# Context norms and gated columns reordered around the latents' queries; the latents' convolution by quadrants of TensorE

**Trace summary.** One profiled execution on the slowest core, in us unless ns is written; L12 is line 12 of the kernel. 1 busy time (PEld: TensorE's weight loads), 2 busy tenths in 40 slices (PEclk: granted clock), 3 DMA queues, 4 the chain that ended last, 5 costly groups with the idle time before them and its releaser, 6 DMA issues.

```text
span 1350.9 us, 21428 instructions; the slowest of 8 cores (1335.7 to 1350.9 us)
## 1 busy us (share of the span) xinstructions
PE 1175.0 (87%) x7570; PEld 586.8 (43%) x7570; DVE 526.2 (39%) x1088; ACT 624.2 (46%) x1181; POOL 93.5 (7%) x178
## 2 busy tenths in 40 slices
PE   1589757988878999999899999968888799999995
PEld 0234424444445444444344454424445365555543
DVE  1222547671763353022256113355675421012248
ACT  2343657746777653211147449547495511221132
POOL 1000001000000000000111011101000011000000
PEclk9989968999889999999999999969887999999998
DMA  9829946563659444440567668536303054324413
GB/s 171 166 48 210 183 112 125 85 123 63 102 101 165 81 80 75 79 79 16 86 108 129 115 112 155 97 67 108 63 1 63 1 99 66 62 48 74 65 35 133
DMA packets 38008, 126.66 MB, mean 94 GB/s; under 512 B 7696, under 2 KB 10896, under 8 KB 31376
## 3 DMA queue, kind: packets, MB, share of 16 engines
q0 software_dynamic: 27104, 103.43, 45.7%
q1 hardware_dynamic: 10800, 21.85, 5.1%
HBM read 217.16 MB, written 11.53 MB: 169 GB/s over the span
## 4 chain that ended last, share of the span: by engine, by line
PE 69%; DMA 9%; DVE 9%; ACT 7%; issue 5%; DVEq 0%; ACTq 0%; SPq 0%; POOLq 0%
PE ps L399 37%; PE ps L504 14%; PE ps L467 5%; PE ps L405 3%; DMA v<-s_m 2%; DVE s_tdve L1423 2%; PE ps L705 2%; PE ps L394 2%; DMA s_ring<-modw 2%; DMA s_x<-xp 2%; DVE s_x L1425 1%; DVE s_tdve L1415 1%; PE ps L822 1%; DMA s_gnt<-gn 1%; DMA s_m<-xt 1%
## 5 line engine op out<-in xcount | busy, mean ns | idle before, releaser
L399 PE MATMUL ps<-s_h,s_ring 128*128 128x512 bf16 (+1 forms) x2736 | 567.8, 366 | 22.0 <-DMA s_ring<-w_in 9.6
L399 PEld LDWEIGHTS ps<-s_h,s_ring 128*128 128x128 bf16 x2736 | 266.8, 99 | 306.8 <-issue 41.6
L1590 DVE TENSOR_TENSOR s_r<-s_tact,ps 128x512 bf16<-128x512 f32 (+1 forms) x114 | 72.4, 636 | 364.1 <-PE ps L399 335.7
L504 PE MATMUL ps<-s_r,s_ring 128*128 128x512 bf16 (+1 forms) x912 | 187.3, 361 | 4.9 <-DMA s_ring<-w_down 4.3
L1113 ACT ACTIVATE s_tact<-ps 128x512 f32<-128x512 f32 (+1 forms) x132 | 73.8, 560 | 227.5 <-PE ps L399 227.3
L990 ACT ACTIVATE s_m<-ps 128x512 f32<-128x512 f32 (+2 forms) x128 | 70.6, 551 | 149.3 <-PE ps L504 74.4
L504 PEld LDWEIGHTS ps<-s_r,s_ring 128*128 128x128 bf16 x912 | 88.9, 98 | 95.4 <-issue 9.1
L394 PE MATMUL ps<-s_sqr,s_ones 128*128 128x512 bf16 (+1 forms) x200 | 71.3, 394 | 41.2 <-ACT s_sqr L968 39.9
L968 ACT ACTIVATE s_sqr<-s_m 128x512 bf16<-128x512 f32 (+1 forms) x104 | 60.5, 592 | 87.8 <-DVE s_m L1598 65.1
L467 PE MATMUL ps<-s_h,s_ring 128*128 128x512 bf16 (+1 forms) x384 | 86.8, 373 | 2.3 <-ACT s_m L990 1.1
L968 ACT ACTIVATE s_sqr<-s_x 128x512 bf16<-128x512 f32 (+1 forms) x96 | 56.5, 607 | 56.5 <-DVE s_x L1425 38.5
(11 more groups left out here) (129 smaller groups left out, 1057.4 us busy)
## 6 DMA issues: line engine op xcount, KB each, us to landing
s_ring<-w_gu POOLq DMA_DIRECT2D x66, 512.0 KB, 6.5
s_ring<-modw POOLq DMA_DIRECT2D x24, 1024.0 KB, 11.5
s_ring<-w_down POOLq DMA_DIRECT2D x48, 352.0 KB, 5.5
s_ring<-w_in POOLq DMA_DIRECT2D x10, 1024.0 KB, 9.5
s_ring<-w_out POOLq DMA_DIRECT2D x8, 1024.0 KB, 8.7
s_x<-xp SPq DMA_DIRECT2D x2, 2048.0 KB, 22.7
s_ring<-w_q POOLq DMA_DIRECT2D x4, 1024.0 KB, 9.6
yT<-s_x SPq DMA_DIRECT2D x16, 256.0 KB, 2.0
```

The lines of the kernel that those rows point to most:

```text
L399: m = e.matmul(out, wv[:, k, c0:c0 + 128], h[:, k, s0:s0 + W], start=k == 0, stop=k == 7)
L504: m = e.matmul(bk[:, 0:W], wv[:, j, :], hid(l, j, g, W), start=j == 0, stop=j == JH - 1)
L1590: e.tensor_tensor(hid(l, j, g, W), TA[ks][:, 0:W], PS[ku][:, 0:W], ALU.mult).then_inc(*DVE_DONE.mark(("hid", l, g, j), ("free", ku), ("fre ...
```

**Starting point.**

- time, median of 3: 1350.82 us
- the profiled execution: time / span of its slowest core: 1352.44 us / 1350.9 us
- spans of the 8 cores: 1335.7 to 1350.9 us
- granted TensorE clock, 8 cores: 0.946 to 0.954
- TensorE matmul busy: 1175.0 us, 87%
- ScalarE busy: 624.2 us, 46%
- VectorE busy: 526.2 us, 39%
- TensorE, full latent taps (L705), 124: 40.5 us
- TensorE, context taps (L601), 496 matmuls: 35.9 us

**Computes.**

```python
def conformer_conv(u, conv_w, conv_b, ln_g, ln_b):
    a, gt = jnp.split(u, 2, axis=-1)
    z = a * jax.nn.sigmoid(gt)
    z = lax.conv_general_dilated(z, conv_w, window_strides=(1,), padding=[(15, 15)],
                                 feature_group_count=CONV_CH) + conv_b
    return jax.nn.silu(layer_norm(z, ln_g, ln_b))

def mixer_conv_diff(h, p, layer, ctx_kv):
    proj = h @ w_in                       # gated columns u, then q, k, v
    conv_out = conformer_conv(u, ...)
    q, k = axial_rope(q), axial_rope(k)   # latents only; their keys also take the cached context
    o = diff_attention(q, k_all, v_all, lam)
    o = rms_norm(o, subln_g) * (1.0 - lam_init)
    return jnp.concatenate([conv_out, o], axis=-1) @ w_out

x = x + g1 * rms_norm(mixed, norm_g[1])
h = rms_norm(x, norm_g[2]) * (1 + sc2) + sh2
```

**Modification.** The latents' queries are projected before the gated columns. The first context projection comes next, then the gated columns with the first context group's norms (`na`) beside them, then the second context projection; the loop keeps only the second group's norms (`nb`). The pieces of the output projection are loaded three times instead of twice, and the modulation pieces stand at other turns. A latent tap becomes four 64x64 diagonals, each on 256 columns, two per bank (banks 3 and 6, before bank 3 alone); its result is copied out by ScalarE (lower half) and VectorE (upper half). Modulation, turned heads and norm sums in the loop share bank 7.

```diff
-    diag_t = sb("diag", [128, 2, 1024], BF16)
+    diag_t = sb("diag", [128, 4, 512], BF16)
...
-    for what in (4, 3, 0, 1, 2):
+    for what in (4, 3, 2):
         plan(("in", 2, what), 4096, win_d[what])
     plan_out(0, 0)
+    for what in (0, 1):
+        plan(("in", 2, what), 4096, win_d[what])
+    plan_out(0, 1)
     plan_mod(1, 0, 12)
     plan_gu(0, 0, 2, 0)
-    plan_out(0, 1)
+    plan_out(0, 2)
...
-    S0_MODS = (2, 5, 12, 22, 25, 32, 42, 45, 52, 62, 65, 72)
+    S0_MODS = (2, 13, 19, 23, 29, 33, 39, 43, 49, 53, 62, 72)
...
         out_a, out_b = mixed_out(0, 0, (0, 1, 2, 3, 4, 5), (7,)), mixed_out(0, 1, (0, 1, 2, 3, 4, 5), (6,))
+        na = norms(("m", 0, 0), ("b", 0, 0), 0, 512, (7,))
+        nb = norms(("m", 0, 1), ("b", 0, 1), 1, 512, (7,))
         pull(out_a, 9)
-        pull(out_b, 7)
+        pull(na, 1)
+        for i in range(2):
+            wv = piece(("in", 2, i), 512)
+            for cc in range(2):
+                c = 2 * i + cc
+                for t, W in ((0, 512), (1, 30)):
+                    hn, h = latent(t)
+                    ba = bank(("aS", t, c), (0, 1, 2, 3, 4, 5))
+                    h_proj(ba[:, 0:W], ("aS", t, c), wv, cc * 128, hn, h, 0, W)
+                    bg = bank(("gS", t, c), (0, 1, 2, 3, 4, 5))
+                    h_proj(bg[:, 0:W], ("gS", t, c), wv, 256 + cc * 128, hn, h, 0, W, ...)
+                pull(na, 3)
+        for c in range(7):
+            pull(out_b, 1)
+            pull(na, 1)
...
-                bk = bank(("conv", 2, c), (3,))
+                bks = [bank(("conv2", h, c), (3 + 3 * h,)) for h in range(2)]
...
                     for j in range(j0, j1):
-                        m = e.matmul(bk, DIAG[("diag", i)][:, (j - j0) * 128:(j - j0 + 1) * 128], zS[:, c, j:j + 512], start=j == 0, stop=j == 30)
+                        for h, q in ((0, 0), (1, 1), (0, 1), (1, 0)):
+                            ch = slice(h * 64, (h + 1) * 64)
+                            m = e.matmul(bks[h][q * 64:(q + 1) * 64, 0:256], dg[ch, j - j0, :], zS[ch, c, j + q * 256:j + q * 256 + 256], start=j == 0, stop=j == 30)
...
         s0_scores(0)
         pull(out_b, 2)
-        pull(na, 1)
+        pull(na, NORM_UNITS)
         pull(nb, 1)
         for u in range(80):
...
-                mod_piece(1, S0_MODS.index(u), (6,))
+                mod_piece(1, S0_MODS.index(u), (7,))
...
-            pull(both, 1)
+            pull(nb, 1)
             s0_out(u)
             if r == 6 and u >= 10:
-                turned(("O", 2, u // 10 - 1), (6,))
+                turned(("O", 2, u // 10 - 1), (7,))
...
+            for q in range(2):
+                e.activation(out=M[0:64, 2, c, q * 256:(q + 1) * 256], in_=PS[key][q * 64:(q + 1) * 64, 0:256], func=AF.Copy, ...)
```

More of the change, by code:

```diff
@@ L280, in build_program @@
     SS = Rotation([ss_t[:, i, :] for i in range(4)])
-    DIAG = Rotation([diag_t[:, i, :] for i in range(2)])
+    DIAG = Rotation([diag_t[:, i, :] for i in range(4)])
     PP0 = Rotation([msb[:, 4096 + i * 512:4608 + i * 512] for i in range(4)])
@@ L461, in mixed_out @@
             for c in range(8):
-                tag = ("out", l, c // 4, 1 if g > 1 - l else 0)
+                tag = ("out", l, c // 4, g if l == 0 else min(g, 1))
                 wv = piece(tag, 512)
@@ L467, in mixed_out @@
                     m = e.matmul(bk[:, 0:W], wv[:, k, (c % 4) * 128:(c % 4 + 1) * 128], hT[:, g, k, 0:W], start=k == 0, stop=k == 7)
-                m.then_inc(*PE_DONE.mark(("out", l, g, c), *([("used", tag)] if g in (1 - l, 2) and c % 4 == 3 else [])))
+                m.then_inc(*PE_DONE.mark(("out", l, g, c), *([("used", tag)] if (l == 0 or g != 1) and c % 4 == 3 else [])))
                 if c >= 2:
@@ L658, in pe_program @@
         swap(("kS", 7), 512, XB0, ALL)
[L659 to L668, removed]
         wv = piece(("in", 2, 2), 512)
@@ L676, in pe_program @@
         out_a, out_b = mixed_out(0, 0, (0, 1, 2, 3, 4, 5), (7,)), mixed_out(0, 1, (0, 1, 2, 3, 4, 5), (6,))
+        na = norms(("m", 0, 0), ("b", 0, 0), 0, 512, (7,))
+        nb = norms(("m", 0, 1), ("b", 0, 1), 1, 512, (7,))
         pull(out_a, 9)
-        pull(out_b, 7)
+        pull(na, 1)
[8 more added lines that the diff above has]
+                    bg = bank(("gS", t, c), (0, 1, 2, 3, 4, 5))
+                    h_proj(bg[:, 0:W], ("gS", t, c), wv, 256 + cc * 128, hn, h, 0, W, *([("used", ("in", 2, i))] if cc == 1 and t == 1 else []))
+                pull(na, 3)
+        for c in range(7):
+            pull(out_b, 1)
+            pull(na, 1)
         def s0_scores(v):
@@ L703, in s0_taps @@
                     w.wait_ge(*ready(("diag", i)))
+                    dg = DIAG[("diag", i)].rearrange("p (n e) -> p n e", e=64)
                     for j in range(j0, j1):
-                        m = e.matmul(bk, DIAG[("diag", i)][:, (j - j0) * 128:(j - j0 + 1) * 128], zS[:, c, j:j + 512], start=j == 0, stop=j == 30)
+                        for h, q in ((0, 0), (1, 1), (0, 1), (1, 0)):
+                            ch = slice(h * 64, (h + 1) * 64)
+                            m = e.matmul(bks[h][q * 64:(q + 1) * 64, 0:256], dg[ch, j - j0, :], zS[ch, c, j + q * 256:j + q * 256 + 256], start=j == 0, stop=j == 30)
                         if j == j1 - 1:
-                            m.then_inc(*PE_DONE.mark(("free", ("diag", i)), *([("conv", 2, c)] if gi == 3 else [])))
+                            m.then_inc(*PE_DONE.mark(("free", ("diag", i)), *([("conv2", h, c) for h in range(2)] if gi == 3 else [])))
                         yield
@@ L729, in pe_program @@
         taps = s0_taps()
-        na = norms(("m", 0, 0), ("b", 0, 0), 0, 512, (7,))
-        nb = norms(("m", 0, 1), ("b", 0, 1), 1, 512, (7,))
-        both = chain(na, nb)
         s0_scores(0)
         pull(out_b, 2)
-        pull(na, 1)
+        pull(na, NORM_UNITS)
         pull(nb, 1)
@@ L740, in pe_program @@
             if u in S0_MODS:
-                mod_piece(1, S0_MODS.index(u), (6,))
+                mod_piece(1, S0_MODS.index(u), (7,))
             r = u % 10
             pull(taps, 6 if r == 0 else 2 if r <= 5 and (u // 10) % 2 == 0 else 2 if r <= 4 else 1 if r == 5 else 0)
-            pull(both, 1)
+            pull(nb, 1)
             s0_out(u)
             if r == 6 and u >= 10:
-                turned(("O", 2, u // 10 - 1), (6,))
-        pull(both, 2 * NORM_UNITS)
-        sums = ln_sums(2, (3, 7))
+                turned(("O", 2, u // 10 - 1), (7,))
+        pull(nb, NORM_UNITS)
+        sums = ln_sums(2, (6, 7))
         pull(sums, 4)
@@ L1037, in conv_out @@
         def conv_out(c):
-            key = ("conv", 2, c)
+            key = ("conv2", 0, c)
             w.wait_ge(*ready(key))
-            e.activation(out=M[:, 2, c, :], in_=PS[key], func=AF.Copy, bias=0.0, scale=1.0).then_inc(*ACT_DONE.mark(("cv", 2, c, 0), ("free", key)))
+            for q in range(2):
+                e.activation(out=M[0:64, 2, c, q * 256:(q + 1) * 256], in_=PS[key][q * 64:(q + 1) * 64, 0:256], func=AF.Copy, bias=0.0, scale=1.0).then_inc(*ACT_DONE.mark(("cv", 2, c, 0), *([("free", key)] if q == 1 else [])))
         def ln_in(g):
@@ L1047, in ln_in @@
                     w.wait_ge(*freed(old))
-                    for h in range(2 if g < 2 else 1):
+                    for h in range(2):
                         w.wait_ge(*ready(("cv", g, c, h)))
@@ L1217, in act_program @@
         for c in range(4):
-            for t, W in ((0, 512), (1, 30)):
-                sigmoid(("gS", t, c), W)
-        for c in range(4):
             swap_in(("qS", c), 512, XB0)
@@ L1223, in act_program @@
         out_a, out_b = mixed_out(0, 0), mixed_out(0, 1)
+        na = norms(("m", 0, 0), ("b", 0, 0), 0, 512)
+        nb = norms(("m", 0, 1), ("b", 0, 1), 1, 512)
         pull(out_a, 9)
-        pull(out_b, 7)
+        pull(na, 1)
+        for c in range(4):
+            for t, W in ((0, 512), (1, 30)):
+                sigmoid(("gS", t, c), W)
+            pull(na, 3)
+        for c in range(7):
+            pull(out_b, 1)
+            pull(na, 1)
         def s0_in(n):
@@ L1230, in s0_in @@
             head_in(("O", 2, n), hT[:, 2, 4 + h, qh * 256:qh * 256 + 256], *([("mix", 0, 2, 4 + h)] if qh == 1 else []))
-        na = norms(("m", 0, 0), ("b", 0, 0), 0, 512)
-        nb = norms(("m", 0, 1), ("b", 0, 1), 1, 512)
-        both = chain(na, nb)
         expo(("SS", 0), ("PS", 0), PP0, 512)
@@ L1462, in diag @@
             dg, old = DIAG.take(("diag", i))
-            w.wait_ge(*ready("tables"))
             w.wait_ge(*freed(old))
[L1465 to L1469, removed]
+            wa = convw_t[:, c * 31 + j0:c * 31 + j1].rearrange("p (n o) -> p n o", o=1).broadcast_to([128, n, 64])
+            ia = half_ident_t[:, :].rearrange("p (o t) -> p o t", o=1).broadcast_to([128, n, 64])
+            e.tensor_tensor(dg[:, 0:n * 64].rearrange("p (n t) -> p n t", t=64), ia, wa, ALU.mult).then_inc(*DVE_DONE.mark(("diag", i)))
         def conv_high(c):
```

(23 more changed lines are left out.)

**Estimate beforehand.** The prediction saw no single bounding engine: norms slow the loop's first part, TensorE binds later. From 1351 us, minus 16 (norms), minus 6 (taps), plus 6 (new stalls) gave 1335 us, range 1322 to 1349.

**After the run.** The edit hardly moved the run time (+0.33%).

The changed kernel takes 1357.11 us (median of 20) against 1352.29 us for the kernel before; the ratio is 1.0033, 95% interval [1.0022, 1.0045]. The prediction was 1335 us. The medians include some disturbed executions; the ratio leaves them out.

A forecast was written before the change was run, and what follows sets the result against it.

The forecast's parts named there:

- the stalls ahead of the loop: Beside gated columns and second projection: moved norms load VectorE, queries' rotation follows the keys' at once; 6 us of new stalls.
- The step on the taps: In the latents' attention loop: 124 quadrant taps at 0.12 us save 13 us of TensorE, of which 6 us count.
- The step on the norms: In the latents' attention loop: 22 turns without norms fall from 1.67 to about 0.95 us each, minus 16 us.
- The rival of the prediction: In the loop: saturated DMA rings hold its old length; new stalls and extra 2 MB remain, 1358 us; no separate chance.

**Why the prediction was wrong.**

**The main cause, outright.** The quadrant taps made the kernel slower, by 7.4 us. The change is three changes, and the runs take them apart. The loop is the 80 turns of the latents' attention, from its first to its last score; the stretch ahead of it begins with the first rotation of a latent key, the one behind it ends with the first context score of layer 1. Means of 8 cores in us, from one kernel to the next:

```
                          ahead of loop   loop   behind it    sum
new order, three loads         +3.5       +2.7      -4.7      +1.5
one group's norms early        +8.7      -12.1      -1.2      -4.6
quadrant taps                  +0.1       +6.5      +0.8      +7.4
```

With the taps put back to full 128x128 ones and all else as changed, the kernel took 1351.49 us, ratio 0.9982 [0.9958, 1.0006], against 1.0033 [1.0022, 1.0045] for the change. Without the quadrants the change would have come out level or a little faster. Against the forecast of -16 us the outcome of +4.3 is 20.3 us off: 13.4 on the taps (-6 against +7.4), 6.2 on the stalls ahead of the loop (6 against 12.2), 3.9 on the norms taken out of the loop (-16 against -12.1), 2.7 on the order in the loop, and 5.9 back from behind the loop.

**The step on the taps failed, in sign.** The prediction said that 124 taps at 0.12 instead of 0.22 us save TensorE 13 us (its figures give 12.4), of which 6 us count. In a long block a tap did take 0.13 us. But the taps are pulled in 48 blocks, 36 of them of two taps, and each block pays about 0.09 us going into the quadrants and as much coming out. Summed by start-to-start times, full taps cost 8 x 1.31 + 36 x 0.435 + 4 x 0.22 = 27.0 us and quadrants 8 x (0.78 + 0.1) + 36 x (0.35 + 0.1) + 4 x (0.24 + 0.1) = 24.6 us: 2.4 us saved, not 13. The estimate of the rate came from blocks of 28 matmuls on 512 columns in the context's part, where the entry does not show. With the same quadrants pulled in 16 blocks of 7 or 8 taps the loop fell by 3.6 us and TensorE's busy time by 5.9, and full taps so grouped moved the loop by 0.7.

**What little was saved came back, and more.** Between the kernel with full taps and the changed one the loop grew 6.5 us: TensorE's busy time by 3.3, idle time inside its batches of matmuls, where it waits for no event, by 3.8, its other waits by -0.5. Busy time grows while columns fall because the mean granted clock in the loop went from 0.94 to 0.84 (0.91 in the kernel before), a mixture of the two levels 1.2 and 2.4 GHz: an estimated 2 x 0.16 x 102.7 = 33 us at the lower level instead of 2 x 0.06 x 96.3 = 12.

**The idle time inside batches was not foreseen at all, and the clock falls behind it.** It is 0.3 us a core before and 4.2 after. It is the wait for instructions: each of the 20 stalls of 0.4 us or more in the changed kernel's loop ends 1.26 to 1.58 us after a packet of 16 KB has landed on the instruction queue, though these packets are 4 to 14 us apart, and on six of the eight cores stalls stand at the same two instructions. The trace shows this by its times; no run varied the fetch. It grows as about 1375 matmuls are put through a shorter loop: 1.3 us where the loop takes 107 to 109 us (quadrants widened to 512 columns, or full taps with 372 spare matmuls), 5.1 where it takes 99 (quadrants in 16 blocks). The Trainium skill, Runtime: NRT & Kernel Launch, Instruction fetch mechanics, describes instructions streamed in blocks of 16 KB over a DMA queue, with the cost mostly hidden; the trace agrees on the blocks, but here the cost is not hidden. What makes a block late was not isolated.

Most of the lost clock follows these stalls. In the second half of the loop (from turn 36) the changed kernel has 15.4 us a core at the lower level against 1.3 with full taps, and 14 of its 17 falls of the clock, with 11.5 of these 15.4 us, come 0.7 to 2.4 us after a stall began. In the first half it has 17.1 against 10.7 us, without such stalls. The Trainium skill, TensorE: Matmul & The Clock Gate, The HAM clock gate, has it that the clock follows how busy TensorE has been of late; the falls behind the stalls agree. With the quadrants widened to 512 columns and nothing else altered in the amount of work, the clock rose to 0.91 and about 13 us of columns cost only 5.9 us; but the stalls shrank from 4.2 to 1.3 us as well, so that run does not show that the columns by themselves held the clock up. Nor does TensorE's mean busy share of the loop order the kernels: it is 0.83 before at clock 0.91, and 0.84 after at 0.84. What lets the clock fall at one moment was not isolated. The prediction had read 0.77 and 1.00 in neighbouring parts of the loop and taken them for properties of the parts, not for something that the change itself would move.

**The step on the norms held in its mechanism; its price was too low.** The prediction took 16 us off the loop for 22 turns without norms. With full taps on both sides, moving one group's norms took 12.1 us off. Its 1.67 us a turn with norms was a mean from the loop's start, and the first 16 turns are long for other reasons: they took 30.0 us before and 31.0 with the norms moved and full taps. Turns 26 to 46, which lost their norms, fell from 29.7 to 20.5 us, 0.46 a turn and not 0.72. The 12.1 also hold the modulation's move to bank 7, which it shares with the norm sums and where it waits 2.4 us a core for ScalarE, as it did not before. It charged 6 us of stalls ahead of the loop for the moved norms and the queries' rotation together; they cost 12.3: 8.7 for the norms and 3.5 for the order. Of the 8.7, 4.4 are waits, nearly all of them norm sums that stand in TensorE's program ahead of gated columns and wait for ScalarE's squares (5.5 us against 1.1), and 4.2 are busy time, the eight sums themselves (8 x 0.22) and a clock of 0.96 instead of 0.98. VectorE's room, which the prediction had read (4.98 of 31 us busy), was not what this depended on: TensorE is busy 70.8 of the stretch's 84.2 us, and a norm is a chain through VectorE, ScalarE and back to TensorE.

**Two small things.** The order lengthened the loop by 2.7 us, unforeseen: at its start the last chunk of the second projection waits 2.6 us for a bank that holds latent scores. And a wait of 4.3 us for down weights at 654 us went away in the kernels with two more pieces in the ring (that the pieces are the reason was not tested); the prediction looked for no change behind the loop.

**The rival of the prediction** gave 1358 us, next to the measured 1357.11, by another route: the DMA rings holding the loop at its old length. The loop did stay long, but full taps under the same transfers took 96.3 us, at a DMA share of 0.80, so the transfers do not hold it at 102.7. The number was right by chance.

**What to carry to other kernels.**

Price a smaller tile by its blocks: count how often the program changes between full and quadrant matmuls, and take the cost of the entry and exit (here 0.2 us a block by the timeline, 0.18 of busy time and 0.11 of the loop by the run that removed 32 of 48) against what each block saves; here, at full clock, two full taps were not worth splitting. Splitting also means more and shorter instructions: where TensorE idles inside a batch and waits for nothing, set the ends of these gaps beside the packets of the instruction queue, and look at the granted clock behind them, since a saving can come back as both. And when a chain is moved into a stretch where one engine has room, look where its links stand in the program of the engine that binds there.

**What the runs showed of the hardware.**

Quadrant matmuls (64x64) on 256 columns start every 32.5 ns in a block of 24, four of them 0.13 us, against 0.22 us for one full matmul on 512 columns; the change between the tile forms costs about 0.09 us each way. TensorE can stall inside a batch for 0.4 to 4.2 us with no event that it waits for: in all eight kernels 67 such stalls in the loop, each ending 1.1 to 1.6 us after a 16 KB packet of the instruction queue has landed. They come when matmuls are many and short and the DMA engines are full: 4.2 us a core in the loop with about 1375 matmuls in 102.7 us, 0.4 us with about 1000 in 96.3. In the changed kernel each of the 13 stalls of 1.5 us or more was followed by a stretch at the lower level of the clock.
